# Experts: the copy and split of the third part of the gated product go ahead of weight unit 16's copy and split

### What is the reference?

```python
def moe_ffn(h, p, j):
    logits = (h @ p['w_router'][j] + p['b_router'][j]).astype(jnp.float32)
    top_v, top_i = lax.top_k(logits, TOP_K)
    gates = jax.nn.softmax(top_v, axis=-1)
    combine = jnp.einsum('blk,blke->ble', gates,
                         jax.nn.one_hot(top_i, N_EXPERTS, dtype=jnp.float32)).astype(h.dtype)
    out = jnp.zeros_like(h)
    for e in range(N_EXPERTS):
        act = jax.nn.silu(h @ p['we_gate'][j, e]) * (h @ p['we_up'][j, e])
        out = out + combine[..., e:e + 1] * (act @ p['we_down'][j, e])
    return out
```

### What does the change do?

In ScalarE's and VectorE's programs for an expert, one line moves up by one place: the copy and the split of the turned third part. TensorE's program and all semaphore waits stay as they are.

```diff
--- before.py
+++ after.py
@@ -1098,8 +1098,8 @@
                 f_high(1, 7)
                 silu(2, 11)
                 h_(15)
+                f_high(2, 2)
                 h_(16)
-                f_high(2, 2)
                 h_(17)
                 if not first:
                     act.wait_ge(S["y_out"], it * 16)
@@ -1659,8 +1659,8 @@
                 f_low(1, 7)
                 product(2, 13)
                 l_(15)
+                f_low(2, 2)
                 l_(16)
-                f_low(2, 2)
                 l_(17)
                 turned_low(it + 1)
 
```

### What does the profiler show before the change?

The page is one execution under the profiler, slowest core; times in us unless marked ns, Lnnn a source line. Parts: engine busy times, 40 slices in busy tenths (PEclk is TensorE's granted clock), DMA queues, the critical chain, the costliest instruction groups (busy, mean ns, idle before and its releaser), DMA issues.

```text
span 990.6 us, 14166 instructions
## 1 busy us (share of the span) xinstructions
PE 894.7 (90%) x5391; PEld 793.6 (80%) x5391; DVE 728.9 (74%) x965; ACT 540.8 (55%) x560; POOL 62.8 (6%) x104
## 2 busy tenths in 40 slices
PE   4998889899999999997898699999999999999960
PEld 4986759899999999975776688888888878887850
DVE  4877983466556446958865688888888888888856
ACT  5327442534434335157502578777777777777740
POOL 2000233000000000011030200000000000000011
PEclk9999769899999999998969599999999999999985
DMA  8820118975536546510234299999999999999933
GB/s 331 336 84 1 46 71 338 420 286 173 187 110 234 191 171 246 216 44 1 86 139 149 88 345 353 396 353 401 356 378 382 381 346 380 367 385 357 395 113 123
DMA packets 40145, 241.70 MB, mean 244 GB/s; under 512 B 5048, under 2 KB 5400, under 8 KB 19344
## 3 DMA queue, kind: packets, MB, share of 16 engines
q1 hardware_dynamic: 32576, 208.53, 55.7%
q0 software_dynamic: 5936, 27.19, 7.0%
q10 hardware_dynamic: 1584, 5.30, 1.3%
HBM read 215.54 MB, written 26.04 MB: 244 GB/s over the span
## 4 chain that ended last, share of the span: by engine, by line
PE 77%; DVE 13%; ACT 6%; issue 2%; DMA 2%; POOLq 0%; ACTq 0%; DVEq 0%; POOL 0%
PE ps L464 11%; PE ps L465 11%; PE ps L466 11%; PE ps L731 8%; PE ps L733 8%; PE ps L732 8%; PE ps L745 3%; PE ps L747 3%; PE ps L746 3%; DVE low L317 3%; DVE ac L1295 2%; PE ps L639 1%; PE ps L479 1%; ACT whi L1026 1%; PE ps L415 1%
## 5 line engine op out<-in xcount | busy, mean ns | idle before, releaser
L317 DVE TENSOR_TENSOR low<-raw,whi 128x2048 fp32r<-128x2048 f32 (+2 forms) x204 | 432.6, 2131 | 117.5 <-ACT whi L838 61.4
L1026 ACT ACTIVATE whi<-raw 128x2048 fp32r<-128x2048 f32 (+1 forms) x144 | 254.9, 1775 | 84.5 <-PE ps L733 35.1
L464 PE MATMUL ps<-nhi,whi 128*128 128x264 f32 x736 | 215.2, 292 | 18.7 <-DVE low L317 13.2
L465 PE MATMUL ps<-nlo,whi 128*128 128x264 f32 x736 | 213.4, 290 | 0.0
L466 PE MATMUL ps<-nhi,low 128*128 128x264 f32 x736 | 212.5, 289 | 0.0
L838 ACT ACTIVATE whi<-raw 128x2048 fp32r<-128x2048 f32 (+1 forms) x60 | 109.4, 1826 | 157.0 <-PE ps L466 155.9
L464 PEld LDWEIGHTS ps<-nhi,whi 128*128 128x128 f32 x736 | 143.2, 195 | 20.3 <-issue 20.2
L731 PE MATMUL ps<-whi,ehi 128*128 128x512 f32 (+1 forms) x384 | 145.6, 379 | 5.9 <-issue 3.5
L733 PE MATMUL ps<-whi,elo 128*128 128x512 f32 (+1 forms) x384 | 143.5, 374 | 0.0
L465 PEld LDWEIGHTS ps<-nlo,whi 128*128 128x128 f32 x736 | 143.1, 194 | 0.1
L732 PE MATMUL ps<-low,ehi 128*128 128x512 f32 (+1 forms) x384 | 143.0, 372 | 0.0
(11 more groups left out here) (355 smaller groups left out, 1102.8 us busy)
## 6 DMA issues: line engine op xcount, KB each, us to landing
raw<-in_w_experts SPq DMA_DIRECT2D x104, 1024.0 KB, 7.0
raw<-in_w_dense SPq DMA_DIRECT2D x54, 1024.0 KB, 4.8
raw<-in_w_experts SPq DMA_DIRECT2D x32, 768.0 KB, 6.5
xs<-zero POOLq DMA_DIRECT2D x5, 2560.0 KB, 29.3
Cs<-in_state_c POOLq DMA_DIRECT2D x2, 2064.0 KB, 11.3
out_new_s<-Cs POOLq DMA_DIRECT2D x2, 2064.0 KB, 7.4
xe<-xs SPq DMA_DIRECT2D x8, 512.0 KB, 8.6
raw<-in_w_experts SPq DMA_DIRECT2D x8, 512.0 KB, 6.4
```

The source lines that it names most:

```text
L317: return engine.tensor_tensor(low[:, u % NRAW, part], raw[:, u % NRAW, part], whi[:, u % NHI, part].bitcast(F32), ALU.subtract)
L464: pe.matmul(o, hi[:, k, c], xhi[:, kx, :], start=first, stop=False)
L465: pe.matmul(o, hi[:, k, c], xlo[:, kx, :], start=False, stop=False)
L1026: act.activation(whi[:, c % NHI, 0:kt * w], raw[:, c % NRAW, 0:kt * w], ACT.Copy).then_inc(hi_done, 1)
```

### How long did it take before?

| | |
|---|---|
| time, median of 3 | 992.15 us (989.92 to 992.47) |
| profiled execution, its own time | 992.45 us |
| its span in the profile | 990.6 us |
| TensorE matmuls busy | 894.7 us (90%) |
| VectorE busy | 728.9 us (74%) |
| ScalarE busy | 540.8 us (55%) |
| chain that ended last | TensorE 77%, VectorE 13%, ScalarE 6% |
| splits of weights on VectorE, all stages (L317) | 432.6 us, 204 of them |
| copies of expert weights on ScalarE (L1026) | 254.9 us, 144 of them |

### What was predicted before the run?

The prediction took TensorE to bound the experts, about 49 us each. Late starts of 7 x 2.2 plus 1.1 gave 16.5 us, of which 14 remain after some is given back: 1006 us, range 999 to 1011.

### Did it help?

Change in run time: +1.8%.

| | before | after |
|---|---|---|
| time, median of 6 runs each | 991.68 us (989.63 to 994.47) | 1009.91 us (1004.94 to 1011.35) |
| ratio, with 95% interval | | 1.0178 (1.0151 to 1.0205) |
| span of the profiled execution | 990.6 us | 1008.9 us |

The kernel became 18.2 us slower. The engines do the same work as before: the page of after has the same number of instructions, and its busy times differ by under 2 us per engine.

The account below looks back on a forecast made before the run.

Parts of the forecast that it names:

- The copy can't come earlier: Third part's copy on ScalarE: it already waits 1.58 us for TensorE's turn, so moving its line gains nothing.
- Unit 16's matmuls late by 1.1 us: TensorE at an expert's end: unit 16's split ends near 758.0, unit 15 at 756.93, so some 1.1 us late.
- The next unit 0 late by 2.2 us: Expert border: VectorE's splits in a row end about 763.6, against a start at 761.34; includes the first 1.1 us.
- A third of a microsecond per expert given back at unit 14: TensorE's 7.0 us of waits for the second part's `flo`: later TensorE presses transfers less, leaving 14 us of loss.
- the prediction's way to no loss: Six raw buffers let transfers run on, TensorE regains all 2.2 us per expert, time stays 992 us; within 0.3%: 0.05.
- the predicted sum: Late starts over eight experts: 7 x 2.2 plus 1.1 for the last, 16.5 us before anything is given back.

### Why was the prediction right?

The prediction named 1006 us in a range of 999 to 1011, as the sum of two late starts of TensorE per expert less a part given back. 1009.9 us were measured, near the upper end, and both late starts are in the trace. An expert's weights come as units 0 to 17; of each, ScalarE makes a rounded copy and VectorE the split, which is the remainder that the rounding leaves.

- **The main cause.** ScalarE executes in order, and the copy of the third part of the gated product waits for TensorE's turn (transposition) of it, behind unit 14's matmuls. With that copy in front, ScalarE idled 3.97 us at an expert's end instead of 1.58, and unit 16's copy, which used to fill that time, came after it. TensorE, the busiest engine, then waited 9.4 us in all (eight experts) for unit 16's split, and 7.3 instead of 2.4 us (seven borders) for the next expert's unit 0. With ScalarE's line moved alone the kernel took 1013.1 us, so that line is enough for the whole loss; with both lines moved and the turn put ahead of unit 14, 992.9 us, so without the long wait the same order costs nothing that the runs could tell from zero. The early turn with the old order was not run.
- The Trainium skill's page "TensorE: Matmul & The Clock Gate", in its section "Architectural detail: the array is 16× 32×32, not 1× 128×128", says that the queues of ScalarE and VectorE are strict first in, first out. The trace agrees: for 3.97 us no copy of a weight unit passed the waiting copy.
- **The copy can't come earlier.** The prediction said so because ScalarE already waited for the turn. That was right: moving the line made the wait longer and the copy no earlier, as TensorE's program had not changed.
- **Unit 16's matmuls late by 1.1 us.** The mechanism was right and the size small: 1.41 us by the starts of TensorE's matmuls, of which the trace calls 1.18 a wait. The prediction let unit 16 start at 756.93 in the kernel before, where it had started at 756.75; it took the end of the split as the start of the matmul, which comes about 0.14 us after the split that released it (718.06 to 718.20 at unit 0, by the chain of waits); and the second matmul comes 0.08 us later than it does in a running row. These three come to 0.40, which covers the difference of 0.3.
- **The next unit 0 late by 2.2 us, as the end of one row of VectorE's work with the 1.1 us inside it.** Right: 1.41 + 0.70 = 2.11, and VectorE ran from unit 16's split at 710.35 to the end of unit 0's at 718.06 without a pause. Each of the two waits also stands alone. With the next inputs' copy and split cut to a quarter, the wait at unit 0 went (one of 2.4 us in all came up at unit 1 instead), that at unit 16 stayed at 9.4 us, and the kernel took 1002.0 us. With VectorE's line moved alone there were 7.4 us at unit 0, none at unit 16, and the kernel took 996.9 us.
- **A third of a microsecond per expert given back at unit 14, because late transfers cause the wait there and a later TensorE presses them less.** This is the step that failed; it took 2.5 us off the sum. TensorE waited 7.0 us at unit 14 before and 6.7 after, so 0.3 came back, and one new wait of 1.1 us at unit 8 of one expert, behind a transfer that landed late, took more than that. There was less to give than the step assumed: in the experts whose transfer came in time TensorE still waited 0.44 to 0.63 us at unit 14, so only about 2.2 of the 7.0 us hung on transfers (an estimate: what the five waits of 0.72 to 1.42 us have above 0.62). So the prediction's way to no loss, with all of it regained in these waits, had even less to draw on than was said. The wait at unit 14 does shrink in other kernels with a late TensorE, to 5.4 us with ScalarE's line moved alone and to 5.9 with the shorter row, one profile each; why not here is open. With nothing given back the predicted sum is 16.5 us, or 1008.5.
- **The sum by the rows.** 8 x 1.41 + 7 x 0.70 = 16.2 us; 0.8 more in the waits at units 14 and 8; 1.3 behind the last expert, mostly a store of 4.93 us instead of 3.31; 0.7 less as the first expert began at 563.5 instead of 564.2. That is 17.6 of the 18.3 us between the two profiled spans; 0.7 is not accounted for. Why the store was slower was not tried; in the profiles of the other kernels it took from 3.27 to 4.87 us, and no step of the prediction speaks of it.

### What carries over to other kernels?

On an engine that works in order, an operation with a long wait stalls everything behind it: put in front of it what is ready, and ask of every move not only what comes earlier but what is now behind the wait. An operation that already waits for its input gains nothing from an earlier place; what would help it is an earlier producer, and here the harm of the order vanished when the producer moved. An engine with spare time on average still has deadlines: 0.76 us of slack at the border was all that VectorE had, and a pause of 1.56 us ahead of the third part was more than that.

### What was not expected of the hardware?

- A stop of TensorE cost more than the idle time that the profile puts beside it: 1.41 us for 1.18 at unit 16. In a running row a matmul lasts 0.39 us and the next starts 0.23 us after it started, so 0.16 us of the lost time is counted as busy; and the second matmul after the stop started 0.31 us after the first instead of 0.23. With VectorE's line moved alone, unit 16 shows no idle time, and its second matmul still started 0.31 us after the first (708.67 after 708.36), so that part doesn't need a long stop.
- The stops did not lower TensorE's clock: in the stretches from 704 to 718 us of after, with both new waits in them, the granted clock was 1.00, the 2.4 GHz level, as it was around the same border in before.
